# Projection by Strassen's product for eight pairs of column blocks

### Which function is being tuned?

```python
def _layer_norm(x, w, b):
    mu = jnp.mean(xf, axis=-1, keepdims=True)
    var = jnp.mean(jnp.square(xf - mu), axis=-1, keepdims=True)
    y = (xf - mu) * lax.rsqrt(var + LN_EPS) * w.astype(jnp.float32) + b.astype(jnp.float32)
...
def _project(x, w_in, b_in):
    z = x @ w_in + b_in          # 1088 tokens x 1024 features, by 1024 x 5528
    (nq, nkv, ng, mq, mk, mv, mo, mi, mf, fq, fk, fv, ff, gm) = jnp.split(z, _split_points(), axis=-1)
...
    xp = _layer_norm(x_prompt, ln_in_w, ln_in_b)
    mix_p, st_p = _mixers_prompt(xp, *mix_w, slopes)
    xp = _layer_norm(alpha * xp + mix_p, ln1_w[l], ln1_b[l])
    xp = _layer_norm(alpha * xp + _moe(xp, *moe_w), ln2_w[l], ln2_b[l])
```

### What does the change do?

Eight pairs of feature blocks, blocks 4 to 19, are no longer computed as six units of 24 matmuls but as nine jobs. The weight of a pair is seen as a 2x2 matrix (two blocks by two halves of the features: A11, A12, A21, A22) and the first 768 tokens as a 2x2 matrix too (two halves of the features by two chunks of 384 tokens). Their product takes seven products of 12 matmuls of 384 columns (P1 to P7, in Winograd's form); the other 320 tokens take two plain jobs of 24 matmuls (pa, pb). GpSimd makes four sums of the weights for each pair (S1 to S4); the four sums of x (T_1 to T_4) are made once by VectorE and GpSimd and split. P2, P4 and P3 accumulate onto the banks of P1, P7 and P5, after these were read out, and VectorE adds the products. Five half-block slots of split weights take the place of two whole ones, and the feature rows have three buffers where there were two.

The rows that are stored to DRAM are the normalised rows without the norm's weight and bias; the mix, with three residual buffers, loads weight and bias and GpSimd applies them tile by tile. The side program's early loads are issued after the last pair, and its weights `w_cmp` after the feature buffers are free.

```diff
+TCH = [(0, 3 * P), (3 * P, 3 * P), (6 * P, T - 6 * P)]
+ROLES = ("P1", "P5", "P6", "P2", "P7", "pa", "P4", "P3", "pb")
+BANK_OF = {"P1": 0, "P2": 0, "pb": 0, "P6": 1, "pa": 1, "P7": 2, "P4": 2, "P5": 3, "P3": 3}
...
-    def early_loads(pool):
+    def early_loads(pool, columns_free):
...
-        pool.dma_start(b["w_cmp"][0:HD], io["nsa_w_ck"][0].rearrange("p d e -> d p e")).then_inc(s["wc_loaded"], 16)
-        pool.dma_start(b["w_cmp"][HD:P], io["nsa_w_cv"][0].rearrange("p d e -> d p e")).then_inc(s["wc_loaded"], 16)
         pool.wait_ge(s["ptab_loaded"], 16)
         for n in range(NP):
             pool.dma_start(b["kcv_pages"][:, n, :], io["cache_nsa"][0, bass.ds(page_of(pool, n), 1)].rearrange("o p r d -> (o p) (r d)")[:, 0:P]).then_inc(s["kpages_loaded"], 16)
+        columns_free()
+        pool.dma_start(b["w_cmp"][0:HD], io["nsa_w_ck"][0].rearrange("p d e -> d p e")).then_inc(s["wc_loaded"], 16)
+        pool.dma_start(b["w_cmp"][HD:P], io["nsa_w_cv"][0].rearrange("p d e -> d p e")).then_inc(s["wc_loaded"], 16)
...
+    slots, slot_in = [0, 1, 2, 3, 4], {}
+    for x in pair_blocks:
...
+        parts += [("S1", x, s1, end[2] if f else Q("P7")), ("A11", x, s0, end[2] if f else Q("pa")), ("S2", x, s2, end[3] if f else Q("P3")),
+                  ("A12", x, s3, end[3] if f else Q("pb")), ("S3", x, s4, end[3] if f else Q("pb")),
+                  ("A22", x, s1, J("P5")), ("S4", x, s2, J("P6")), ("A21", x, s3, J("pa"))]
...
+            for t in range(NT):
+                sp.wait_ge(s["xhat_done"], t + 1)
+                sp.dma_start(k.xn_dram[t * P:t * P + rows(t), :], b["x_in"][0:rows(t), t, :]).then_inc(s["xhat_stored"], 16)
...
+            def combined(j):
+                x, role = jobs[j]
+                bank_free(j)
...
+                weights, moving = {"P1": (("A11",), x_part(low, 0)), "P5": (("S1",), t_part(T_1)), "P6": (("S2",), t_part(T_2)), "P2": (("A12",), x_part(high, 0)),
+                                   "P7": (("S3",), t_part(T_3)), "pa": (("A11", "A12"), x_part(slice(0, KD), 2)), "P4": (("A22",), t_part(T_4)),
+                                   "P3": (("S4",), x_part(high, 1)), "pb": (("A21", "A22"), x_part(slice(0, KD), 2))}[role]
+                pe.wait_ge(s["w_lo_done"], max(part_at[(w, x)] for w in weights))
...
+                more = role in ("P2", "P4", "P3")
...
+                for half, what in enumerate(weights):
+                    slot = slot_in[x][what]
+                    for kk in range(HK):
+                        for wt, xx in (("w_hi", 0), ("w_hi", 1), ("w_lo", 0)):
+                            mm = nc.tensor.matmul(k.ps[bank[j]][:, 0:w], b[wt][:, slot, kk, :], moving[xx][:, half * HK + kk, :],
+                                                  start=(n == 0 and not more), stop=(n == total - 1), skip_group_check=more)
...
-            def scale(t):
-                r = rows(t)
-                dve.wait_ge(s["ln_rows_loaded"], 32)
...
-                nc.vector.tensor_tensor(b["x_norm"][0:r, t % NX, :], b["x_in"][0:r, t, :], b["ln_w"][0:r, :], ALU.mult).then_inc(s["xscaled"], 1)
...
+            def differences():
+                dve.wait_ge(s["x_lo_done"], 2 * KD)
+                step(nc.vector.tensor_tensor(full(T_1), x_at("x_hi", 0, 1), x_at("x_hi", 0, 0), ALU.subtract))
+                step(nc.vector.tensor_tensor(full(T_1), full(T_1), x_at("x_lo", 0, 1), ALU.add))
+                nc.vector.tensor_tensor(full(T_1), full(T_1), x_at("x_lo", 0, 0), ALU.subtract).then_inc(s["t_full"], 1)
+                dve.wait_ge(s["t_full"], 1)
+                dve.wait_ge(s["xhat_stored"], 16 * NT)
...
+                step(nc.vector.tensor_tensor(full(T_2), x_at("x_hi", 1, 1), full(T_1), ALU.subtract))
...
+                t_low(T_1)
...
+                step(nc.vector.tensor_tensor(full(T_4), x_at("x_hi", 1, 0), full(T_2), ALU.subtract))
...
+                t_low(T_2)
...
+            moving = differences()
+            next(moving)
...
+            def read_pair(j):
...
+                if role == "P6":
+                    dve.wait_ge(s["act_read"], read_of[(x, "P1")][1])
+                    nc.vector.tensor_tensor(b["u_sum"][:, 0, :], b["u_sum"][:, 0, :], ps, ALU.add).then_inc(s["dve_read"], 1)
...
-            pool.wait_ge(s["ln_rows_loaded"], 32)
-            for t in range(NT):
...
-                nc.gpsimd.tensor_tensor(xn, xn, b["ln_b"][0:r, :], ALU.add).then_inc(s["xnorm_done"], 1)
...
+            total, other = b["w_sum"][:, 0], b["w_sum"][:, 1]
+            for x in pair_blocks:
+                for y in (x, x + 1):
+                    pool.wait_ge(s[f"w_loaded{y % RAW}"], raw_count(y))
+                if x > FIRST_PAIR:
+                    pool.wait_ge(s["w_lo_done"], part_at[("S4", x - 2)])
+                nc.gpsimd.tensor_tensor(total, raw_of("A21", x), raw_of("A22", x), ALU.add).then_inc(s["sum_done"], 1)
+                if x > FIRST_PAIR:
+                    pool.wait_ge(s["w_lo_done"], part_at[("S3", x - 2)])
+                nc.gpsimd.tensor_tensor(other, raw_of("A11", x), raw_of("A21", x), ALU.subtract).then_inc(s["sum_done"], 1)
+                pool.wait_ge(s["w_lo_done"], part_at[("S1", x)])
+                nc.gpsimd.tensor_tensor(total, total, raw_of("A11", x), ALU.subtract).then_inc(s["sum_done"], 1)
+                pool.wait_ge(s["w_lo_done"], part_at[("S2", x)])
+                nc.gpsimd.tensor_tensor(total, raw_of("A12", x), total, ALU.subtract).then_inc(s["sum_done"], 1)
+
+            pool.wait_ge(s["mm_done"], units_from)
+            early_loads(pool, lambda: columns_free(pool))
...
+            sp.dma_start(b["ln_in"][:, 0, :], io["ln_in_w"].partition_broadcast(P)).then_inc(s["ln_in_loaded"], 16)
+            sp.dma_start(b["ln_in"][:, 1, :], io["ln_in_b"].partition_broadcast(P)).then_inc(s["ln_in_loaded"], 16)
+            load_residual(k, sp, x_of(XRES - 1), ps, XRES - 1)
             for kk in range(WRAW, KD):
...
-                dve.wait_ge(ps[f"xr_loaded{t % XRES}"], 16 * (t // XRES + 1))
+                dve.wait_ge(s["res_normed"], t + 1)
                 dve.wait_ge(s["mix_mm"], t + 1)
...
+            def residual(t):
...
+                nc.gpsimd.tensor_tensor(x_of(t), x_of(t), b["ln_in"][0:r, 0, :], ALU.mult).then_inc(s["res_scaled"], 1)
+                pool.wait_ge(s["res_scaled"], t + 1)
+                nc.gpsimd.tensor_tensor(x_of(t), x_of(t), b["ln_in"][0:r, 1, :], ALU.add).then_inc(s["res_normed"], 1)
```

More of the change, by code:

```diff
@@ L1063, in project @@
     nc, io = k.nc, k.io
-    NX, RAW, XF, SIG, RING = 2, 3, 3, 3, 4
+    RAW, XF, SIG, RING, FS = 3, 3, 3, 4, 3
+    HK, W3 = KD // 2, 3 * P
+    FIRST_PAIR, PAIRS = 4, 8
+    AFTER = FIRST_PAIR + 2 * PAIRS
+    pair_blocks = range(FIRST_PAIR, AFTER, 2)
     st, b, s = phase(k, "proj", dict(
         lnw_col=[P, KD], lnb_col=[P, KD], stats=[P, 12], mean_var=[P, NT, 2], var_eps=[P, NT], rstd=[P, NT],
[L1067 to L1071, removed]
@@ new lines, in project, with put @@
+        + [f"x_loaded{i}" for i in range(NT)] + [f"w_loaded{i}" for i in range(RAW)]
+        + [f"feat_stored{i}" for i in range(FS)] + [f"tok_stored{i}" for i in range(2)] + [f"sig_stored{i}" for i in range(SIG)])
+    def put(stack, sizes):
+        b.update({n: stack.enter_context(nc.sbuf_tensor(f"proj_{n}", shape, F32R if n in PARTS else F32, side="right")) for n, shape in sizes.items()})
+    with ExitStack() as first:
+        put(first, dict(x_in=[P, NT, D]))
+    with ExitStack() as first:
+        put(first, dict(t_full=[P, 4, 2, HK, W3]))
@@ L1075, in project @@
+    with ExitStack() as first:
+        put(first, dict(t_parts=[P, 4, 2, HK, W3], x_full=[P, XF, W3], feat=[P, FS, T], tok=[P, 2, PT, P], w_sum=[P, 2, HK, P], u_sum=[P, 2, W3]))
     ss = {n: nc.alloc_semaphore(f"side_{n}") for n in SIDE_SEMS}
@@ new lines, in project @@
+    jobs += [(x, role) for x in pair_blocks for role in ROLES]
+    units_from = len(jobs)
+    jobs += [(x, n) for x in range(AFTER, NB) for n in range(3)]
+    at = {job: j for j, job in enumerate(jobs)}
+    end = {x: at[(x, 2)] for x in range(NB) if not in_pair(x)}
+    for x in pair_blocks:
+        end[x], end[x + 1] = at[(x, "P3")], at[(x, "pb")]
+    side_unit = lambda j: 3 * AFTER + j - units_from
+    side_start = units_from + SIDE_FROM - 1 - 3 * AFTER
+    bank, ring = [], [0, 2, 3, 1]
@@ new lines, in project @@
+    for j, (x, role) in enumerate(jobs):
+        if in_pair(x):
+            if role == "P1" and x > FIRST_PAIR:
+                ring = [ring[1], ring[3], ring[0], ring[2]]
+            bank.append(ring[BANK_OF[role]])
+        else:
+            bank.append(j % RING if x < FIRST_PAIR else [ring[1], ring[2], ring[3], ring[0]][(j - units_from) % RING])
+    read_of, acts, dves = {}, 0, 0
+    for x, role in jobs:
+        if not in_pair(x) or role in ("P1", "P2", "pa", "pb"):
+            acts += 1
+            read_of[(x, role)] = ("act_read", acts)
@@ new lines, in project @@
+    for x in pair_blocks:
+        for role in ("P6", "P7", "P5", "P4", "P3"):
```

(168 more changed lines are left out.)

287 lines of the change are left out of this document (179 added, 108 removed).

### Where does the old version spend its time?

One profiled execution on the slowest core, in us unless ns is written; L12 is line 12 of the kernel. 1 busy time (PEld: TensorE's weight loads), 2 busy tenths in 40 slices (PEclk: granted clock), 3 DMA queues, 4 the chain that ended last, 5 costly groups with the idle time before them and its releaser, 6 DMA issues. The chain is left out here.

```text
span 1481.3 us, 23707 instructions
## 1 busy us (share of the span) xinstructions
PE 1370.8 (93%) x8939; PEld 1187.4 (80%) x8939; DVE 610.0 (41%) x1598; ACT 516.0 (35%) x964; POOL 365.1 (25%) x460
## 2 busy tenths in 40 slices
PE   4999999999999999988899987989987999999985
PEld 3999999999898989975666656978866788888842
DVE  6133212221323224115677656873554333333326
ACT  4522222132132222116546655540002334334336
POOL 5311140010202000001434213721133322322317
PEclk9999999999999999988999998999995999999998
DMA  7154385154534223956004008662116887888955
GB/s 214 46 168 159 114 227 158 48 153 102 178 84 144 62 65 84 141 190 136 1 2 160 20 24 264 215 235 86 71 50 198 264 269 256 270 278 275 323 231 196
DMA packets 188963, 228.31 MB, mean 154 GB/s; under 512 B 47606, under 2 KB 157302, under 8 KB 187486
## 3 DMA queue, kind: packets, MB, share of 16 engines
q1 hardware_dynamic: 176270, 186.25, 41.6%
q0 software_dynamic: 12592, 40.71, 8.7%
HBM read 167.89 MB, written 60.19 MB: 154 GB/s over the span
## 5 line engine op out<-in xcount | busy, mean ns | idle before, releaser
L1261 PE MATMUL psum<-proj_x_hi,proj_w_hi 128*128 128x362 f32 (+1 forms) x1056 | 358.6, 340 | 2.5 <-POOL proj_x_lo L1467 2.5
L1261 PE MATMUL psum<-proj_x_lo,proj_w_hi 128*128 128x362 f32 (+1 forms) x1056 | 347.9, 329 | 0.0
L1261 PE MATMUL psum<-proj_x_hi,proj_w_lo 128*128 128x362 f32 (+1 forms) x1056 | 347.8, 329 | 0.0
L1261 PEld LDWEIGHTS psum<-proj_x_hi,proj_w_hi 128*128 128x128 f32 x1056 | 200.5, 190 | 9.7 <-POOL proj_x_lo L1467 4.0
L1261 PEld LDWEIGHTS psum<-proj_x_lo,proj_w_hi 128*128 128x128 f32 x1056 | 200.8, 190 | 0.0
L1261 PEld LDWEIGHTS psum<-proj_x_hi,proj_w_lo 128*128 128x128 f32 x1056 | 200.3, 190 | 0.0
L1386 DVE TENSOR_TENSOR proj_w_lo<-proj_w_raw,proj_w_hi 128x1024 fp32r<-128x1024 f32 x44 | 53.9, 1225 | 271.1 <-ACT proj_w_hi L1294 271.0
L1323 ACT ACTIVATE proj_sig<-psum,proj_bias 128x362 f32<-128x362 f32 (+1 forms) x72 | 40.3, 563 | 241.3 <-PE psum L1261 232.4
L2852 PEld LDWEIGHTS psum<-moe_xgt,expert_gate_w 128*128 128x128 f32 x512 | 85.5, 194 | 13.2 <-issue 13.2
L2852 PE MATMUL psum<-moe_xgt,expert_gate_w 128*128 128x192 f32 x512 | 92.4, 335 | 0.7 <-ACT moe_xgt L2898 0.7
L2852 PE MATMUL psum<-moe_xgt,expert_up_w 128*128 128x192 f32 x512 | 88.4, 326 | 0.0
(11 more groups left out here) (492 smaller groups left out, 2412.3 us busy)
## 6 DMA issues: line engine op xcount, KB each, us to landing
proj_w_raw<-in_w_in SPq DMA_DIRECT2D x43, 512.0 KB, 5.0
expert_gate_w<-in_moe_w_gate SPq DMA_DIRECT2D x16, 1024.0 KB, 5.6
expert_up_w<-in_moe_w_up SPq DMA_DIRECT2D x16, 1024.0 KB, 10.9
expert_down_w<-in_moe_w_down SPq DMA_DIRECT2D x16, 1024.0 KB, 7.6
merge_sig<-gate_scratch SPq DMA_DIRECT2D x24, 544.0 KB, 3.8
gate_scratch<-proj_sig SPq DMA_DIRECT2D x48, 181.0 KB, 1.9
feature_scratch<-proj_feat SPq DMA_DIRECT2D x13, 512.0 KB, 3.0
token_scratch<-proj_tok SPq DMA_DIRECT2D x10, 512.0 KB, 4.7
```

The costliest lines, as they stand in the source:

```text
L1261: mm = nc.tensor.matmul(k.ps[u % RING][:, 0:w], b[wt][:, x % 2, kk, :], b[xx][:, kk, a0:a0 + w], start=(kk == 0 and i == 0), stop=(kk == K ...
```

### What were the times without the change?

| | us |
|---|---|
| time, median of three runs | 1494.42 (1486.82 to 1496.4) |
| the profiled execution, own time | 1482.88 |
| its span in the profile | 1481.3 |
| TensorE busy with matmuls | 1370.8 (93%) |
| VectorE busy | 610.0 (41%) |
| ScalarE busy | 516.0 (35%) |
| GpSimd busy | 365.1 (25%) |

### What happened to the run time?

The edit cost 1.6% of the run time.

The changed kernel takes 1511.15 us (median of four runs, 1506.47 to 1519.81) beside 1493.3 us for the kernel before: the ratio is 1.0157, with a 95% interval from 1.0117 to 1.0197. It is slower, where 8 us of gain were forecast: by 17.9 us between the two medians, by some 23 us by the ratio on record, which is not the quotient of the two medians. The profiled execution has a span of 1508.7 us, 27.4 us more than before.

A forecast was written before the change was run, and what follows sets the result against it. TensorE's matmul cadence was taken to bound the projection: eight pairs save about 16 us, less 3 us at the start and 5 us in the mix, net 8 us, giving 1486 us, 8 times in 10 between 1473 and 1499 us.

The forecast's parts named there:

- the list of exposed costs: Added work of VectorE and GpSimd is mostly hidden; exposed are only 3 us before the third block and 5 us in the mix.
- the start: Projection before the third block: VectorE does nine operations, 16 us in all, behind the split of x; TensorE waits 3 us.
- the mix: 1.5 MB of row loads precede later weights, and GpSimd needs two 3.2 us passes before the first residual sum: 5 us.
- The strongest way to a slower time: Chain of GpSimd's sum, ScalarE's copy and VectorE's split exposed once a pair: 22 us, ending at 1508 us; slower by over 1%: 0.13.
- What the products save: Projection's eight pairs: 12 matmuls and 4,608 columns fewer a pair save about 16 us, all on the path.
- The cadence of the matmuls: In the projection, records of 328 ns overlap, so each matmul's price is the cadence, 0.163 us.
- the two readings offered: Saving a pair in the projection: 2.0 us if time goes with instructions, 2.1 us if with columns.

### Why was the prediction wrong?

**The main cause.** The change is slower because it moves the side program's early loads, 4 MB and 1 MB of cached pages with them, from 197 us, where 138 us lay before their first use, to 303 us, beside the last stores and in front of the stage that reads them. With that move alone, made in the kernel before, the time grew by a ratio of 1.0162 (1.0107 to 1.0216), as much as by the whole change (1.0157), and the merge-gate stage grew from 355.9 to 376.9 us, as in the changed kernel (377.1). TensorE stood still for 17.6 us there in one wait. The rest of the change about cancels: 16.8 us gained by the pairs, 8.6 lost at the start and 8.3 in the mix.

**The step that failed** is the list of exposed costs: the prediction said that what is added is mostly hidden and that two places look exposed, the start at 3 us and the mix at 5. The third and largest was in the diff, which issues these loads after the last pair, and it was given no price; it cost 21.1 us. The two that were named were sized at half: 16.9 us instead of 8, so that without the late loads the forecast gain of 8 us would have come to about nothing. The strongest way to a slower time that the prediction named, GpSimd's sums exposed once a pair, didn't happen: from 100 to 300 us TensorE was busy throughout. That it ended at 1508 us, close to the measured 1511.15, is chance.

**What the products save** was right: about 16 us were forecast, and from block 4's first matmul to the first gate unit read the changed kernel takes 190.2 us where the kernel before takes 207.0, 16.8 less. The cadence of the matmuls was the right price, and of the two readings offered, time by instructions or by columns, it is by columns: 4,608 fewer of them at 0.46 ns are 2.1 us a pair.

**The start** was forecast at 3 us and cost 8.6. The forecast priced VectorE's nine sums and splits at 1.8 us each by their own rate, put them behind the split of x, and let TensorE wait only for the third block. In the trace they begin at 41.9 us, while GpSimd still splits x, and take up to 2.4 us; they slow GpSimd's splits from 0.87 us to 2.3 us each, so that TensorE waits earlier: it was busy for 6.1 of the 10 us from 50 us on, and its clock was 0.66 from 60 to 70 us. With VectorE's sums made only after all of x was split, the splits took 0.87 us again and the merge gates began 5.2 us sooner; the rest of the 8.6 us was not taken apart. The total did not fall, as the merge-gate stage with the late loads grew by 6.5 us; TensorE waited no longer there, but its clock was lower, for a reason that stays open.

**The mix** was forecast at 5 us and cost 8.3. Its direction was right: with the scaling of the rows left out it took 121 us again, as before the change. GpSimd's passes were cheaper than forecast, 2.4 us and not 3.2; part of the term that was missing is again VectorE beside GpSimd, since its late splits of the weights took 2.5 us instead of 1.25.

**Another order of the DMAs** was tried once. When the loads waited for the last token store, the store landed in 5.5 us instead of 25.3, but then the load of the compressed keys took 24.1 us, TensorE waited 15.3 us for it, and the kernel was no faster (ratio 1.0201). Whether another order would help is open: about half of the 4 MB, the decoding table and the states, is first read at 414.7 us or later, and no run put these behind the transfers that the stage waits for.

### What carries over to other kernels?

When a change needs memory that other data was loaded into early, price the load again at its new place: its bytes, the transfers around it, and the distance to its first use, which the trace of the kernel before shows. Ask of each of these loads when it is first read, as not all of them may be needed at once. A saving on the busiest engine is lost where the next stage's inputs come later. And two engines that are both lightly used are not free to each other: look for how long one's operations take while the other's run, before moving row passes to either.

### What did the runs show of the hardware?

VectorE and GpSimd slow each other well beyond what their busy shares suggest. In the mix VectorE's last pass over 128x1024 values took 3.34 us in the median beside GpSimd's 2.4 us pass, and 1.28 us before the change and again with the scaling left out; a copy of only 64 columns took 3.48 us at 67 us and ended as another pass of GpSimd ended (70.4 us); the same copy took 0.18 us at 75 us where GpSimd was idle:

```profile
L2725 DVE SCALAR_TENSOR_TENSOR pre_x_res<-pre_x_res,mix_rstd,pre_lb x6: 1335/3343/3361, 1023.1 to 1118.4; 128x1024 f32<-128x1024 f32 x6
```

```profile
1023.00 2.40 POOL L2857 TENSOR_TENSOR mix_x_third<-mix_x_third,mix_ln_in 128x1024 f32<-128x1024 f32 x1
```

```profile
66.97 3.48 DVE L1667 COPY new_nq_t<-proj_feat 128x64 f32<-128x64 f32 x1
```

```profile
66.05 4.36 POOL L1769 TENSOR_TENSOR proj_t_full<-proj_t_full,proj_x_lo 128x1536 f32<-128x1536 f32 x1
```

VectorE's first such pass starts at 1023.14 us, 0.14 us after GpSimd's, and lasts about as long as the rest of that one (2.26 us) and its own 1.28 us together (3.54). The Trainium skill, page "SBUF — State Buffer", section "SBUF: two separate sides", says that the two engines share a port pair: of a VectorE instruction with two inputs in SBUF and a GpSimd instruction that reads SBUF, the one that starts first holds it to its end while the other waits. For the pass of two row inputs this trace agrees, 3.34 us beside that sum of 3.54.

After a wait of 17.6 us TensorE's clock was 0.50 in the stretch without work and still 0.78 on average in the next 10 us, so such a wait costs somewhat more than its length.
